# Three float32r products for each V tile, a five-slot ring, and V sums kept in PSUM

## The chip, the cores and the metric

The kernel runs on one core of a Trainium2 chip. The metric is the device time of one execution in microseconds (us); lower is better. The median of three runs of the kernel before is 3900.76 us (3898.01 to 3901.25).

## The reference, cut to what matters

One layer mixes a sequence of 512 tokens of width 2048 (an RWKV-7 group, a short convolution, an output projection w_out) and then adds a product-key expert layer with 16384 single-neuron experts. The part that the change is about is that last one:

```python
def block(args):
    xt, it, gt = args
    u = jnp.take(u_tab, it, axis=0)
    act = jax.nn.gelu(jnp.einsum('pd,pkd->pk', xt, u)) * gt
    vv = jnp.take(v_tab, it, axis=0)
    return jnp.einsum('pk,pkd->pd', act, vv)
```

Each token picks 128 experts: u_tab and v_tab are 16384 x 2048 float32 each, `it` are the picks and `gt` their gates. After it comes an RMS norm.

## The kernel before

The 512 tokens are two spans of 256. For the first span the expert layer is computed by **rows**: 512 gathers of 1 MB (one pick of each of 128 tokens), first 256 from peer_u, then 256 from peer_v, by indirect DMAs that GpSimd issues (L1690) into four buffers `gath`. VectorE takes one gathered buffer at a time: a dot product for a u row (L1199), a multiply-add onto `acc` for a v row (L1205). Buffer r is gathered again once row r is used (`row_used`). Most rows are spread over other stages of the second span, and `rows_in_segment` says how many go where in the pass that follows.

For the second span the expert layer is **dense**: all 16384 experts for 256 tokens, with a table of gates that is zero for experts not picked. The experts are 128 tiles of 128, in 16 groups of 8 (`GROUP`). A **U tile** (`u_tile`, L850) multiplies 1 MB of peer_u with the tokens: 16 matmuls of 256 columns, each recorded as two. ScalarE and VectorE make gelu of it (`d_copies`, `d_tanh`, `inner_of`, `gelu_of`), and `by_gates` multiplies a group with the gates, loaded back from memory by `load_G`. A **V tile** (`v_tile`, L869) multiplies those activations `act_g` with 1 MB of peer_v into eight PSUM banks: 8 float32 matmuls of 512 columns, each recorded as two. The banks gather over the 8 tiles of a group, and `sum_up` (L1641) then adds all eight to `x_mid` on VectorE.

The order is `TILES`: U0, U1, then U2, V0, U3, V1, ... U15, V13, V14, V15. While U1 runs, the table of gates is built too (`hots` on VectorE, L1624 and L1628; `gate_batch` on TensorE, L886; copies and stores by ScalarE): the **gate stage**. Every engine has its own program in this fixed order, with semaphores between them. SyncE issues the loads of tiles into a `ring` of three slots of 1 MB, each load behind a wait that the slot's last tile is used, and the gate loads `load_G` stand in the same queue.

float32 matmuls and float32r ones differ: where the first span's w_out stage uses float32r, the kernel splits each operand into a high part (a copy rounded to float32r, by ScalarE, L937 and L947) and a low part (the difference, by VectorE, L1215 and L1222), and adds three products, each one record: high x high, high x low, low x high (L801 to L803).

## Time and profile before

| | us |
|---|---|
| median of three runs | 3900.76 |
| the profiled execution | 3917.84 |
| its span, first to last instruction | 3916.0 |
| its dense pass from U2 to V15's last matmul | 1688 |

The span is one execution on the one core, with a mean granted TensorE clock of 0.965. The profiled execution is 17.1 us longer than the median. The page gives busy shares; the dense pass is read from timelines, windows and waits. PE is the matmul side of TensorE, PEld its weight loads, DVE is VectorE, ACT is ScalarE, POOL is GpSimd, SP is SyncE.

### The profile page before, as it was taken

How to read it: one execution, taken by the hardware profiler on the slowest of the kernel's cores; microseconds unless marked ns; L12 is line 12 of the kernel's file. 1: busy time of each engine (PE TensorE's matmuls, PEld its weight loads, DVE VectorE, ACT ScalarE, POOL GpSimd, SP SyncE). 2: the span in 40 equal slices, each digit the busy share in tenths (PEclk: the TensorE clock that was granted, in tenths of full speed). 3: DMA queues.
4: the chain of work that ended last, by engine and by line, in shares of the span. 5: the costliest groups of instructions: out<-in, count | busy, mean ns of one | idle time of the engine just before them, and what ended most of it. 6: DMA issues, size and time to landing. Idle time of an engine off the chain costs nothing.

```text
span 3916.0 us, 50182 instructions
## 1 busy us (share of the span) xinstructions
PE 3611.3 (92%) x21814; PEld 2725.6 (70%) x21814; DVE 2391.7 (61%) x3196; ACT 563.5 (14%) x812; POOL 750.0 (19%) x516
## 2 busy tenths in 40 slices
PE   8999998992999966789996889999999999999998
PEld 6899977882788865438886746666666666666653
DVE  3874643899685499846988744444454554445442
ACT  2542222000121011000003300000000000000000
POOL 0000000223211133312221122222222222222210
PEclk9999999995999978899998999999999999999999
DMA  3432244898678787887886778888888988878874
GB/s 127 149 129 88 88 151 161 317 348 307 244 293 299 259 307 284 311 322 290 322 327 256 272 298 321 318 324 316 327 329 336 351 341 323 312 281 331 327 302 153
DMA packets 177243, 1071.53 MB, mean 274 GB/s; under 512 B 16256, under 2 KB 49152, under 8 KB 49408
## 3 DMA queue, kind: packets, MB, share of 16 engines
q1 hardware_dynamic: 100992, 514.64, 35.3%
q0 software_dynamic: 73728, 536.90, 35.2%
q10 hardware_dynamic: 2304, 16.78, 1.1%
q8 instruction: 172, 2.82, 0.3%
q14 instruction: 47, 0.39, 0.0%
HBM read 1047.29 MB, written 20.97 MB: 273 GB/s over the span
## 4 chain that ended last, share of the span: by engine, by line
PE 71%; DVE 20%; DMA 4%; issue 3%; ACT 1%; POOL 0%; DVEq 0%; SPq 0%; ACTq 0%
PE bank L869 21%; PE bank L850 21%; PE bank L605 11%; DVE gath L1199 7%; PE bank L627 3%; PE bank L601 2%; PE bank L799 2%; DMA ring<-in_peer_v 2%; PE bank L602 2%; PE bank L603 2%; DMA gath<-in_peer_u,pick_i 1%; PE bank L663 1%; PE bank L664 1%; PE bank L886 1%; DVE S L1628 1%
## 5 line engine op out<-in xcount | busy, mean ns | idle before, releaser
L869 PE MATMUL bank<-ring,S 128*128 128x512 f32 x2048 | 888.9, 596 | 27.3 <-DMA ring<-in_peer_v 15.3
L850 PE MATMUL bank<-hT,ring 128*128 128x256 f32 x4096 | 887.8, 378 | 0.0
L850 PEld LDWEIGHTS bank<-hT,ring 128*128 128x128 f32 x4096 | 772.1, 189 | 116.2 <-issue 6.2
L605 PE MATMUL bank<-hT,ring 128*128 128x256 f32 (+1 forms) x3680 | 811.0, 380 | 17.8 <-DVE hT L1294 16.4
L605 PEld LDWEIGHTS bank<-hT,ring 128*128 128x128 f32 x3680 | 695.1, 190 | 122.7 <-DVE hT L1294 16.9
L869 PEld LDWEIGHTS bank<-ring,S 128*128 128x128 f32 x2048 | 390.8, 191 | 517.4 <-issue 498.0
L1205 DVE SCALAR_TENSOR_TENSOR acc<-gath,gates,acc 128x2048 f32<-128x2048 f32 x256 | 601.7, 2350 | 205.3 <-DMA gath<-in_peer_v,pick_i 194.1
L1690 POOL DMA_INDIRECT gath<-in_peer_u,pick_i x256 | 336.9, 1316 | 1722.7 <-DVE dots L1199 980.8
L1690 POOL DMA_INDIRECT gath<-in_peer_v,pick_i x256 | 412.9, 1613 | 1297.3 <-DVE acc L1205 1248.3
L1199 DVE CUSTOM_DVE_ANT_0 gath<-gath,h 128x2048 f32<-128x2048 f32 x256 | 582.8, 2291 | 60.4 <-DMA gath<-in_peer_u,pick_i 54.4
L1598 DVE SCALAR_TENSOR_TENSOR w2a<-w2a,S 128x512 f32<-128x512 f32 x64 | 44.3, 693 | 440.3 <-ACT w2a L1124 440.3
L1121 ACT ACTIVATE S<-bank 128x512 f32<-128x512 f32 x64 | 38.2, 597 | 1432.0 <-PE bank L850 1432.0
L1641 DVE TENSOR_TENSOR S<-bank,S 128x512 f32<-128x512 f32 x128 | 88.5, 692 | 215.6 <-PE bank L869 215.5
L627 PE MATMUL bank<-S 64*64 64x64 f32 x3712 | 162.9, 237 | 36.0 <-DVE hT L1433 7.7
L603 PE MATMUL bank<-acc_r,ring_r 128*128 128x258 f32 x675 | 192.0, 285 | 0.0
L627 PEld LDWEIGHTS bank<-S 64*64 64x64 f32 x3712 | 150.2, 150 | 47.3 <-DVE hT L1433 8.1
L601 PE MATMUL bank<-acc_r,h_r 128*128 128x258 f32 x450 | 138.1, 307 | 11.0 <-DVE ring_r L1215 8.8
L602 PE MATMUL bank<-hT_r,h_r 128*128 128x258 f32 x480 | 137.4, 286 | 0.0
L603 PEld LDWEIGHTS bank<-acc_r,ring_r 128*128 128x128 f32 x675 | 129.8, 192 | 0.0
L799 PE MATMUL bank<-ring,yT 128*128 128x512 f32 x256 | 114.9, 611 | 8.5 <-DVE yT L1479 5.9
L886 PE MATMUL bank<-S 128*128 128x128 f32 x512 | 65.5, 286 | 40.7 <-DVE S L1628 40.7
L799 PEld LDWEIGHTS bank<-ring,yT 128*128 128x128 f32 x256 | 49.9, 196 | 73.9 <-issue 70.6
(264 smaller groups left out, 3202.1 us busy)
## 6 DMA issues: line engine op xcount, KB each, us to landing
ring<-in_peer_uT SPq DMA_DIRECT2D x128, 1024.0 KB, 5.1
ring<-in_peer_v SPq DMA_DIRECT2D x128, 1024.0 KB, 8.7
ring<-in_w_in SPq DMA_DIRECT2D x96, 1024.0 KB, 4.9
ring<-in_wq SPq DMA_DIRECT2D x64, 1024.0 KB, 6.5
ring<-in_w_out SPq DMA_DIRECT2D x32, 1024.0 KB, 5.1
gate_scr<-yT ACTq DMA_DIRECT2D x16, 1024.0 KB, 3.9
yT<-gate_scr SPq DMA_DIRECT2D x16, 1024.0 KB, 10.8
S<-in_x SPq DMA_DIRECT2D x8, 1024.0 KB, 9.7
```

The source lines that it names most:

```text
L601: pe.matmul(out, hi, x, start=(k == 0), stop=False)
L602: pe.matmul(out, hi, hT_r[:, k * WID:(k + 1) * WID], start=False, stop=False)
L603: mm = pe.matmul(out, ring_r[:, slot, k * P:(k + 1) * P], x, start=False, stop=(k == KT - 1))
L605: mm = pe.matmul(banks[i % 4][:, 0:n], ring[:, slot, k * P:(k + 1) * P], rhs(k), start=(k == 0), stop=(k == KT - 1))
L627: mm = pe.matmul(bank[rows, h * CHUNK:(h + 1) * CHUNK], lhsT[i](h)[rows, :], rhs[i](h, q)[rows, :], start=(i == 0), stop=(i == terms - 1))
L799: mm = pe.matmul(out, y, w, start=(i == 0), stop=(i == KT - 1))
L850: mm = pe.matmul(bank[:, j % 2 * SPAN:(j % 2 + 1) * SPAN], ring[:, slot, k * P:(k + 1) * P], hT_v[:, k, PAD:PAD + SPAN], start=(k == 0), s ...
L869: mm = pe.matmul(banks[4 * b + n][:, :], act_g[g % (AHEAD + 1)][:, j * SPAN + b * P:j * SPAN + (b + 1) * P], ring[:, slot, n * 512:(n + 1) ...
L886: mm = pe.matmul(bank[:, t * NKEYS:(t + 1) * NKEYS], hot1[n % 2][:, 4 * half + t, :], hot2[n % 2][:, 4 * half + t, :], start=True, stop=True)
L1199: ins = dve.tensor_tensor_reduce(gath[:, slot, :], gath[:, slot, :], h2[:, b, :], 1.0, 0.0, ALU.mult, ALU.add, dots[:, b, k:k + 1])
L1205: ins = dve.scalar_tensor_tensor(out=acc[:, b, :], in0=gath[:, slot, :], scalar=gates[:, b, k:k + 1], in1=acc[:, b, :], op0=ALU.mult, op1= ...
L1690: pool.indirect_dma_start(gath[:, slot, :], None, A[("peer_u", "peer_v")[table]], bass.IndirectOffsetOnAxis(ap=pick_i[:, b, k:k + 1], axis ...
```

## The change

- V tiles: each of the 8 float32 matmuls becomes three float32r ones. ScalarE copies the V tile to a high part (`v_split_hi`, three buffers), VectorE writes the low part in place (`v_split_lo`), both two tiles ahead in the order (`SPLIT_AHEAD`). The activations of a group are split in four pieces (`act_split_hi`, into one buffer; `act_split_lo`).
- The ring has five slots from U2 on, the two new ones in `h2`. There is one buffer of gates in place of two.
- Six of the eight PSUM sums of V stay in banks 0 to 5 from V0 to V15. The two others (banks 6 and 7) are shared with the U tiles, and `sum_up` adds these two after each group, and all eight after the last.
- Rows: none in the gate stage and none after V12. Before, the 256 v rows were spread over U1 to V13 (29 groups), now over U2 to V12 (26 groups), and by tiles instead of pairs of tiles.

```diff
-U_ROWS_END, ROWS_END = 0, SEGMENTS.index(("V", GROUPS - 3))
+WIDE_RING = 5
...
+GATES_AT = [("U", AHEAD, GROUP - 1)] + [("U", _g + AHEAD, 1) for _g in range(1, GROUPS - AHEAD)]
+GATES_AT += [("V", _g - 1, GROUP - 2) for _g in range(GROUPS - AHEAD, GROUPS)]
+ACT_SPLIT_AT = [GATES_AT[0]] + [("U", _g + AHEAD, 2) for _g in range(1, GROUPS - AHEAD)]
+ACT_SPLIT_AT += [("V", _g - 1, GROUP - 1) for _g in range(GROUPS - AHEAD, GROUPS)]
+
+SPLIT_AHEAD = 2
+V_HI = 3
+
+
+U_ROWS_END, ROWS_END = 0, SEGMENTS.index(("V", GROUPS - 4))
...
     first, last, total = (0, U_ROWS_END, U - OWN[-1] - sum(ROWS.values())) if i <= U_ROWS_END else (
-        U_ROWS_END + 1, ROWS_END, N_ROWS - U)
-    if i > ROWS_END:
+        AHEAD, ROWS_END, N_ROWS - U)
+    if i > ROWS_END or U_ROWS_END < i < AHEAD:
         return 0
...
-        G_in = [yT_flat[:, i * D:(i + 1) * D] for i in range(2)]
+        G_in = yT_flat[:, 0:D]
+
+        act_hi_r = yT_r[:, :, :].rearrange("p k t -> p (k t)")[:, D:2 * D]
+        act_lo_r = [S_r[:, (BLOCKS + i) * D:(BLOCKS + i + 1) * D] for i in range(AHEAD + 1)]
+        v_hi_r = [S_r[:, q0 + i * D:q0 + (i + 1) * D] for i in range(V_HI)]
+        ring_of = [ring[:, i, :] for i in range(RING)] + [h2[:, i, :] for i in range(WIDE_RING - RING)]
+        ring_r_of = [ring_r[:, i, :] for i in range(RING)] + [h2_r[:, i, :] for i in range(WIDE_RING - RING)]
...
+        def acc_bank(b, n):
+
+            return banks[3 * b + n if n < 3 else 6 + b]
...
+            if m < WIDE_FROM:
+                return m, m % RING, 16 * (m // RING + 1)
+            n, slot = divmod(m - WIDE_FROM, WIDE_RING)
+            return m, slot, 16 * (n + 1 + (WIDE_FROM // RING if slot < RING else 0))
...
-                sp.wait_ge(ring_used, m - RING + 1)
+                if m < WIDE_FROM + RING:
+                    sp.wait_ge(ring_used, m - RING + 1)
+                elif m < WIDE_FROM + WIDE_RING:
+                    sp.wait_ge(row_used, U)
+                else:
+                    sp.wait_ge(ring_used, m - WIDE_RING + 1)
...
-                sp.dma_start(ring[:, slot, :], src).then_inc(ring_ready[slot], 16)
-                if (kind, g, j) == ("U", AHEAD, 2):
+                sp.dma_start(ring_of[slot], src).then_inc(ring_ready[slot], 16)
+                if (kind, g, j) == ("U", AHEAD, 4):
                     load_G(0)
-                    load_G(1)
-                if (kind, j) == ("V", 2) and g + 2 < GROUPS:
-                    load_G(g + 2)
-                if i == ROWS_END * GROUP + GROUP + 4:
+                if (kind, j) == ("V", 5) and g + 1 < GROUPS:
+                    load_G(g + 1)
...
                 _, slot, ready = ring_item(1, RING_PER_SPAN + i)
-                bank = banks[j // 2]
-                if j % 2 == 0:
-                    if g == 0:
-                        pe.wait_ge(*tile_taken(1, W_TILES + Q_TILES - 4 + j // 2))
-                    elif g <= AHEAD:
-                        pe.wait_ge(d_out, 2 * ((g - 1) * PAIRS_G + j // 2 + 1))
+                p = g * PAIRS_G + j // 2
+                bank = banks[6 + p % 2]
+                if j % 2 == 0 and p >= 2:
+                    if g > AHEAD and j < 4:
+                        pe.wait_ge(summed, 2 * (g - AHEAD - 1) + j // 2 + 1)
                     else:
-                        pe.wait_ge(summed, 8 * (g - AHEAD - 1) + j // 2 + 1)
+                        pe.wait_ge(d_out, 2 * (p - 1))
                 pe.wait_ge(ring_ready[slot], ready)
                 for k in range(KT):
-                    mm = pe.matmul(bank[:, j % 2 * SPAN:(j % 2 + 1) * SPAN], ring[:, slot, k * P:(k + 1) * P],
+                    mm = pe.matmul(bank[:, j % 2 * SPAN:(j % 2 + 1) * SPAN], ring_of[slot][:, k * P:(k + 1) * P],
                                    hT_v[:, k, PAD:PAD + SPAN], start=(k == 0), stop=(k == KT - 1))
                 mm.then_inc(ring_used, 1)
 
...
-                _, slot, ready = ring_item(1, RING_PER_SPAN + TILES.index(("V", g, j)))
-                pe.wait_ge(ring_ready[slot], ready)
-                for b in (0, 1) if j == GROUP - 1 else (1, 0):
-                    if j == 0:
-                        if b:
-                            pe.wait_ge(act_made, g + 1)
-                            if g:
-                                pe.wait_ge(summed, 8 * g)
-                            else:
-                                pe.wait_ge(gate_out, 2 * BATCHES)
-                        else:
-                            pe.wait_ge(d_out, 2 * PAIRS_G * min(g + AHEAD + 1, GROUPS))
-                    for n in range(4):
-                        mm = pe.matmul(banks[4 * b + n][:, :], act_g[g % (AHEAD + 1)][:, j * SPAN + b * P:j * SPAN + (b + 1) * P],
-                                       ring[:, slot, n * 512:(n + 1) * 512], start=(j == 0), stop=(j == GROUP - 1))
-                        if j == GROUP - 1 and (b, n) != (1, 3):
-                            mm.then_inc(v_mm, 1)
+                _, slot, _ = ring_item(1, RING_PER_SPAN + TILES.index(("V", g, j)))
+                v = g * GROUP + j
+                pe.wait_ge(v_lo_made, v + 1)
+                kept, shared = [(b, n) for b in range(BLOCKS) for n in range(3)], [(b, 3) for b in range(BLOCKS)]
+                if j == GROUP - 1:
+                    order = shared + kept if g < GROUPS - 1 else [(b, n) for b in range(BLOCKS) for n in range(4)]
+                else:
+                    order = kept + shared
+                if j % 2 == 0:
+                    pe.wait_ge(act_lo_made, g * PAIRS_G + j // 2 + 1)
+                if j == 0 and g == 0:
+                    pe.wait_ge(gate_out, 2 * BATCHES)
+                for b, n in order:
+                    if j == 0 and (b, n) == (0, 3):
+                        pe.wait_ge(d_out, 2 * PAIRS_G * min(g + AHEAD + 1, GROUPS))
+                    if j == 0 and n == 3 and g:
+                        pe.wait_ge(summed, 2 * (g - 1) + b + 1)
+                    first, last = (j == 0 and (n == 3 or g == 0)), (j == GROUP - 1 and (n == 3 or g == GROUPS - 1))
+                    ts, cs = slice(j * SPAN + b * P, j * SPAN + (b + 1) * P), slice(n * 512, (n + 1) * 512)
+                    out, v_hi = acc_bank(b, n)[:, :], v_hi_r[v % V_HI][:, cs]
+                    pe.matmul(out, act_hi_r[:, ts], v_hi, start=first, stop=False)
+                    pe.matmul(out, act_hi_r[:, ts], ring_r_of[slot][:, cs], start=False, stop=False)
+                    mm = pe.matmul(out, act_lo_r[g % (AHEAD + 1)][:, ts], v_hi, start=False, stop=last)
+                    if last and (b, n) != order[-1]:
+                        mm.then_inc(v_mm, 1)
                 mm.then_inc(ring_used, 1)
...
+                    bank = banks[m % 4]
...
-                    continue
+
+            def v_split_hi(t):
+
+                kind, g, j = TILES[t]
                 if kind == "U":
-                    for p in range(g * PAIRS_G, (g + 1) * PAIRS_G):
-                        d_copies(p)
-                        d_tanh(p)
-                if i == U_ROWS_END:
-                    gelu_tanhs(0)
-                if i == ROWS_END + 1:
+                    return
+                v = g * GROUP + j
+                _, slot, ready = ring_item(1, RING_PER_SPAN + t)
+                act.wait_ge(ring_ready[slot], ready)
+                if v >= V_HI:
+                    act.wait_ge(ring_used, tiles_used("V", *divmod(v - V_HI, GROUP)))
+                act.activation(v_hi_r[v % V_HI], ring_of[slot], ACT.Copy).then_inc(v_hi_made, 1)
+
+            def act_split_hi(g):
+
+                act.wait_ge(act_made, g + 1)
+                if g:
+                    act.wait_ge(ring_used, tiles_used("V", g - 1, GROUP - 1))
+                else:
+                    act.wait_ge(stage_stored[1], 16 * (STAGES // 2))
+                for i in range(PAIRS_G):
+                    cs = slice(i * 512, (i + 1) * 512)
+                    act.activation(act_hi_r[:, cs], act_g[g % (AHEAD + 1)][:, cs], ACT.Copy).then_inc(act_hi_made, 1)
+
+            for t in range(AHEAD * GROUP, len(TILES)):
+                kind, g, j = TILES[t]
+                if t + SPLIT_AHEAD < len(TILES):
+                    v_split_hi(t + SPLIT_AHEAD)
+                if kind == "U" and j % 2:
+                    d_copies(g * PAIRS_G + j // 2)
+                    d_tanh(g * PAIRS_G + j // 2)
+                if (kind, g, j) in ACT_SPLIT_AT:
+                    act_split_hi(ACT_SPLIT_AT.index((kind, g, j)))
+                if t == (ROWS_END + 3) * GROUP - 1:
...
+            def v_split_lo(t):
+
+                kind, g, j = TILES[t]
+                if kind == "U":
+                    return
+                v = g * GROUP + j
+                _, slot, _ = ring_item(1, RING_PER_SPAN + t)
+                dve.wait_ge(v_hi_made, v + 1)
+                dve.tensor_tensor(ring_r_of[slot], ring_of[slot], v_hi_r[v % V_HI].bitcast(F32), ALU.subtract)\
+                   .then_inc(v_lo_made, 1)
+
+            def act_split_lo(g):
+
+                for i in range(PAIRS_G):
+                    cs = slice(i * 512, (i + 1) * 512)
+                    dve.wait_ge(act_hi_made, g * PAIRS_G + i + 1)
+                    dve.tensor_tensor(act_lo_r[g % (AHEAD + 1)][:, cs], act_g[g % (AHEAD + 1)][:, cs],
+                                      act_hi_r[:, cs].bitcast(F32), ALU.subtract).then_inc(act_lo_made, 1)
...
-                for i in range(8):
-                    b, n = divmod(i, 4)
+                every = [(b, n) for b in range(BLOCKS) for n in range(4)]
+                for i, (b, n) in enumerate(every if g == GROUPS - 1 else [(0, 3), (1, 3)]):
                     if i < 7:
-                        dve.wait_ge(v_mm, 7 * g + i + 1)
+                        dve.wait_ge(v_mm, 2 * g + i + 1)
                     else:
                         dve.wait_ge(ring_used, tiles_used("V", g, GROUP - 1))
                     cs = slice(n * 512, (n + 1) * 512)
-                    dve.tensor_tensor(x_mid[:, b, cs], banks[i][:, :], x_mid[:, b, cs], ALU.add).then_inc(summed, 1)
+                    dve.tensor_tensor(x_mid[:, b, cs], acc_bank(b, n)[:, :], x_mid[:, b, cs], ALU.add).then_inc(summed, 1)
...
+            for t in range(AHEAD * GROUP, len(TILES)):
+                kind, g, j = TILES[t]
+                if t + SPLIT_AHEAD < len(TILES):
+                    v_split_lo(t + SPLIT_AHEAD)
+                if kind == "U" and j % 2:
+                    inner_of(g * PAIRS_G + j // 2)
+                    gelu_of(g * PAIRS_G + j // 2)
+                if (kind, g, j) in GATES_AT:
+                    by_gates(GATES_AT.index((kind, g, j)))
+                rows(rows_in_segment(t // GROUP, j, GROUP))
+                if (kind, j) == ("V", GROUP - 1):
                     sum_up(g)
-                if i == U_ROWS_END:
-                    gelus(0)
-                if i == ROWS_END + 1:
+                if (kind, g, j) in ACT_SPLIT_AT:
+                    act_split_lo(ACT_SPLIT_AT.index((kind, g, j)))
+                if t == (ROWS_END + 3) * GROUP - 1:
                     final(0)
```

On VectorE, in one V group in the middle of the pass. Before: 11 v rows (`acc`), the eight sums of the group, the gates of the next one (L1615), and the next U group's gelu and rows.

```order
L1205 SCALAR_TENSOR_TENSOR acc<-gath,gates,acc 128x2048 x11
L1641 TENSOR_TENSOR S<-bank,S 128x512 x8
L1615 TENSOR_TENSOR S<-S,yT 128x2048
L1598 SCALAR_TENSOR_TENSOR w2a<-w2a,S 128x512
L1607 SCALAR_TENSOR_TENSOR S<-w2a,S 128x512
L1205 SCALAR_TENSOR_TENSOR acc<-gath,gates,acc 128x2048 x2
L1598 SCALAR_TENSOR_TENSOR w2a<-w2a,S 128x512
L1607 SCALAR_TENSOR_TENSOR S<-w2a,S 128x512
```

After (L1270 is a row, L1691 a low part of a V tile whose slot is in `ring` or in `h2`, L1725 a sum), the last part of such a V group and its two sums:

```order
L1691 TENSOR_TENSOR ring_r<-ring,S_r 128x2048
L1270 SCALAR_TENSOR_TENSOR acc<-gath,gates,acc 128x2048
L1691 TENSOR_TENSOR ring_r<-ring,S_r 128x2048
L1270 SCALAR_TENSOR_TENSOR acc<-gath,gates,acc 128x2048
L1691 TENSOR_TENSOR ring_r<-ring,S_r 128x2048
L1270 SCALAR_TENSOR_TENSOR acc<-gath,gates,acc 128x2048 x2
L1691 TENSOR_TENSOR h_r<-h,S_r 128x2048
L1270 SCALAR_TENSOR_TENSOR acc<-gath,gates,acc 128x2048
L1691 TENSOR_TENSOR h_r<-h,S_r 128x2048
L1270 SCALAR_TENSOR_TENSOR acc<-gath,gates,acc 128x2048 x3
L1725 TENSOR_TENSOR S<-bank,S 128x512 x2
L1270 SCALAR_TENSOR_TENSOR acc<-gath,gates,acc 128x2048 x2
```

Low parts of V tiles now stand between the rows, and the sums that release the next U group stand behind the rows of the last three tiles.

On ScalarE, whose queue held nothing in a V group before, from the last U tiles to the next gelu. L1212 is the high part of a V tile, L1162 to L1170 belong to a pair of U tiles:

```order
L1170 ACTIVATE w2a<-w2a 128x512
L1212 ACTIVATE S_r<-h 128x2048
L1212 ACTIVATE S_r<-ring 128x2048
L1162 ACTIVATE S<-bank 128x512
L1165 ACTIVATE w2a<-bank 128x512
L1170 ACTIVATE w2a<-w2a 128x512
L1212 ACTIVATE S_r<-ring 128x2048 x2
L1212 ACTIVATE S_r<-h 128x2048 x2
L1212 ACTIVATE S_r<-ring 128x2048 x2
L1162 ACTIVATE S<-bank 128x512
```

The high parts of the first two V tiles are made ahead of the last U pair's copies (L1162), the other six behind its tanh (L1170).

## Rows read from the trace of the kernel before

**Rows 1.** The page: the span and the busy time of the engines.

```profile
span 3916.0 us, 50182 instructions
PE 3611.3 (92%) x21814; PEld 2725.6 (70%) x21814; DVE 2391.7 (61%) x3196; ACT 563.5 (14%) x812; POOL 750.0 (19%) x516
```

**Rows 2.** Timeline of TensorE, 3500 to 3700 us: start, length, instructions of one group.

```profile
3517.40 55.10 PE L869 MATMUL bank<-ring,S 128*128 128x512 f32 x128
3572.33 55.42 PE L850 MATMUL bank<-hT,ring 128*128 128x256 f32 x256
3627.59 55.10 PE L869 MATMUL bank<-ring,S 128*128 128x512 f32 x128
```

**Rows 3.** Waits of TensorE, 2217 to 3905 us: total, times, longest (us).

```profile
PE bank L869 <- DMA ring<-in_peer_v: 15.3, 4, 7.6
PE bank L869 <- issue: 10.3, 1, 10.3
PE bank L869 <- DVE S L1641: 1.8, 2, 0.9
```

**Rows 4.** Windows: length; busy and count of PE, PEld, DVE, ACT, POOL; clock; DMA share; GB/s.

```profile
2346.60:3682.50 1335.90, 1325.46 (x4609) 872.14 (x4608) 653.55 (x417) 82.32 (x144) 341.69 (x212) 1.00 0.84 327
2760.00:2770.00 10.00, 10.00 (x25) 4.43 (x24) 5.00 (x3) 0.00 (x0) 1.87 (x2) 1.00 1.01 421
2970.00:2980.00 10.00, 10.00 (x25) 4.50 (x24) 4.70 (x2) 0.00 (x0) 1.87 (x2) 1.00 1.01 420
2980.00:2990.00 10.00, 10.00 (x24) 4.37 (x24) 6.54 (x3) 0.00 (x0) 1.87 (x2) 1.00 1.01 422
```

**Rows 5.** Timeline of TensorE in the first span's w_out stage, 598 to 606 us.

```profile
599.98 0.39 PE L801 MATMUL bank<-gath_r,acc_r 128*128 128x512 f32 x1
600.21 0.39 PE L802 MATMUL bank<-ring_r,acc_r 128*128 128x512 f32 x1
600.43 0.39 PE L803 MATMUL bank<-gath_r,yT_r 128*128 128x512 f32 x1
...
605.42 0.39 PE L801 MATMUL bank<-gath_r,acc_r 128*128 128x512 f32 x1
```

**Rows 6.** DVE and ACT groups by line: count, busy us, mean ns, idle before.

```profile
L1205 DVE SCALAR_TENSOR_TENSOR acc<-gath,gates,acc 128x2048 f32<-128x2048 f32 x256 | 601.7, 2350 | 205.3 <-DMA gath<-in_peer_v,pick_i 194.1 <-DVE acc L1205 0.9
L1215 DVE TENSOR_TENSOR ring_r<-ring,h_r 128x2048 fp32r<-128x2048 f32 x30 | 68.7, 2292 | 17.4 <-ACT h_r L937 16.7
L1641 DVE TENSOR_TENSOR S<-bank,S 128x512 f32<-128x512 f32 x128 | 88.5, 692 | 215.6 <-PE bank L869 215.5
L937 ACT ACTIVATE h_r<-ring 128x2048 fp32r<-128x2048 f32 x30 | 57.4, 1917 | 71.2 <-DMA ring<-in_w_in 66.2 <-PE bank L603 5.0
```

**Rows 7.** Timeline of VectorE while the gates are built.

```profile
2111.41 2.35 DVE L1205 SCALAR_TENSOR_TENSOR acc<-gath,gates,acc 128x2048 f32<-128x2048 f32 x1
...
2121.81 1.23 DVE L1624 TENSOR_TENSOR S<-S,con 128x1024 f32<-128x1024 f32 x1 [1.67 <-PE bank L886]
```

**Rows 8.** Timeline of all engines at the first V group's start.

```profile
2272.53 0.60 ACT L1121 ACTIVATE S<-bank 128x512 f32<-128x512 f32 x1 [11.34 <-PE bank L850]
...
2275.04 0.69 DVE L1607 SCALAR_TENSOR_TENSOR S<-w2a,S 128x512 f32<-128x512 f32 x1 [0.69 <-ACT w2a L1129]
...
2280.38 2.28 DVE L1615 TENSOR_TENSOR S<-S,yT 128x2048 f32<-128x2048 f32 x1
...
2282.76 22.82 PE L869 MATMUL bank<-ring,S 128*128 128x512 f32 x48 [10.27 <-issue]
```

**Rows 9.** Timeline of POOL and VectorE, 2954 to 2980 us, in a V group.

```profile
2959.56 3.01 POOL L1690 DMA_INDIRECT gath<-in_peer_v,pick_i  x1 [9.56 <-DVE acc L1205]
2968.14 0.94 POOL L1690 DMA_INDIRECT gath<-in_peer_v,pick_i  x1 [0.30 <-issue]
...
2970.39 2.35 DVE L1205 SCALAR_TENSOR_TENSOR acc<-gath,gates,acc 128x2048 f32<-128x2048 f32 x1 [3.37 <-DMA gath<-in_peer_v,pick_i]
2975.41 2.35 DVE L1205 SCALAR_TENSOR_TENSOR acc<-gath,gates,acc 128x2048 f32<-128x2048 f32 x1 [2.67 <-DMA gath<-in_peer_v,pick_i]
```

**Rows 10.** DMA issues of the page: KB each, median us from issue to landing.

```profile
ring<-in_peer_v SPq DMA_DIRECT2D x128, 1024.0 KB, 8.7
yT<-gate_scr SPq DMA_DIRECT2D x16, 1024.0 KB, 10.8
gath<-in_peer_v,pick_i POOLq DMA_INDIRECT x256, 12.1
```

**Rows 11.** Windows at TensorE's longest DMA wait (columns as in group 4).

```profile
3418.00:3426.00 8.00, 0.74 (x1) 0.50 (x2) 3.57 (x2) 0.00 (x0) 1.33 (x2) 0.62 1.02 424
3426.00:3440.00 14.00, 14.00 (x29) 6.04 (x28) 10.54 (x5) 0.00 (x0) 8.58 (x5) 0.85 0.92 372
```

More of the change, by code:

```diff
@@ L399, in hymba @@
         lora_loaded = sem("lora_loaded")
-        ring_ready = [sem(f"ring_ready{i}") for i in range(RING)]
+        ring_ready = [sem(f"ring_ready{i}") for i in range(WIDE_RING)]
         ring_used = sem("ring_used")
@@ L433, in hymba @@
         stage_stored = [sem(f"stage_stored{i}") for i in range(2)]
-        G_loaded = [sem(f"G_loaded{i}") for i in range(2)]
+        G_loaded = sem("G_loaded")
+        v_hi_made, v_lo_made = sem("v_hi_made"), sem("v_lo_made")
+        act_hi_made, act_lo_made = sem("act_hi_made"), sem("act_lo_made")
         d_out, tanh_out = sem("d_out"), sem("tanh_out")
@@ L497, in load_G @@
             def load_G(g):
-                for i in range(2):
-                    sp.wait_ge(stage_stored[i], 16 * (STAGES // 2))
-                if g >= 2:
-                    sp.wait_ge(act_made, g - 1)
-                sp.dma_start(G_in[g % 2].rearrange("p (s n) -> p s n", s=STAGES),
+                if g == 0:
+                    for i in range(2):
+                        sp.wait_ge(stage_stored[i], 16 * (STAGES // 2))
+                else:
+                    sp.wait_ge(act_made, g)
+                sp.dma_start(G_in.rearrange("p (s n) -> p s n", s=STAGES),
                              A["gate_scr"][:, :, g * GROUP * STAGE:(g + 1) * GROUP * STAGE].rearrange("s p n -> p s n"))\
-                  .then_inc(G_loaded[g % 2], 16)
+                  .then_inc(G_loaded, 16)
             def load_gain():
@@ L879, in gate_batch @@
                     m = 2 * n + half
-                    bank = banks[4 + m % 4]
+                    bank = banks[m % 4]
                     if m >= 4:
@@ L891, in _ @@
                 u_tile(0, j)
-            pe.wait_ge(score_out, 2 * SIDES)
+            for i in range(4):
+                pe.wait_ge(*tile_taken(1, W_TILES + Q_TILES - 1 - i))
             pe.wait_ge(pick, PICK_SPAN + TK_SPAN[1] + len(GATES) + 1)
@@ L895, in _ @@
                 for b in range(BLOCKS):
-                    mm = pe.transpose(banks[4 + a][:, b * P:(b + 1) * P], by_token[:, a, b, :], ident)
+                    mm = pe.transpose(banks[a][:, b * P:(b + 1) * P], by_token[:, a, b, :], ident)
                 mm.then_inc(turned3, 1)
@@ L1141, in _ @@
                 act.wait_ge(turned3, a + 1)
-                act.activation(by_pick_T[:, a, :], banks[4 + a][:, 0:SPAN], ACT.Copy).then_inc(turned3_out, 1)
+                act.activation(by_pick_T[:, a, :], banks[a][:, 0:SPAN], ACT.Copy).then_inc(turned3_out, 1)
             if U_ROWS_END == 0:
@@ L1154, in _ @@
                         act.activation(by_e[:, 4 * q:4 * q + 4, :],
-                                       banks[4 + q][:, :].rearrange("p (t e) -> p t e", t=4), ACT.Copy).then_inc(gate_out, 1)
+                                       banks[q][:, :].rearrange("p (t e) -> p t e", t=4), ACT.Copy).then_inc(gate_out, 1)
                     act.wait_ge(gate_out, 4 * s + 4)
@@ L1159, in _ @@
                     d_tanh(PAIRS_G + j // 2)
[L1160 to L1162 removed]
+            def v_split_hi(t):
+                kind, g, j = TILES[t]
                 if kind == "U":
[L1164 to L1169 removed]
+                    return
[9 more added lines that the diff above has]
+                    act.wait_ge(ring_used, tiles_used("V", g - 1, GROUP - 1))
+                else:
+                    act.wait_ge(stage_stored[1], 16 * (STAGES // 2))
[12 more added lines that the diff above has]
+                if t == (ROWS_END + 3) * GROUP - 1:
                     final_roots(0)
```

33 lines of the change are left out of this document (9 added, 24 removed).

## The prediction

> **What bounds the kernel now.** The page gives TensorE as 92% busy [rows 1], but a mean over stages says little, so I read the dense pass alone. In TensorE's timeline a V group starts at 3517.40, a U group at 3572.33 and the next V group at 3627.59: 54.93 us and 55.26 us, with no gap between them [rows 2]. The waits over U2 to V15 add to 27.4 us of 1688: 15.3 on four loads of V tiles, 10.3 at the start of V0 (called issue there; what is late is shown below), 1.8 on sums [rows 3]. So TensorE's own work sets the pace, and a faster V tile shortens the chain until something else is late. The windows say what is near: from 2346.6 to 3682.5 the DMA engines carry 327 GB/s at a share of 0.84, VectorE is busy 653.55 of 1335.9 us (49%), ScalarE 6%. Inside V groups the DMA engines are full, at 420 to 422 GB/s [rows 4].
>
> **V tiles.** A V group costs 54.93 us for 64 float32 products, 0.858 each. In the w_out stage float32r products of the same shape (128x512) start at 599.98 and 605.42 with 24 steps between them: 0.2267 us each [rows 5]. A V group becomes 192 of these, 43.5 us, or 5.44 per tile in place of 6.87. The saving is 11.4 us a group, 182.7 over 16. Weight loads lie under the products in those rows, and the starts are evenly spaced. Upper bound of the price: if three products cost what the float32 one does, this term is nil.
>
> **What VectorE gets.** A low part of a V tile is 2.29 us (the same shape, L1215), a row 2.35 (L1205), an operation of 128x512 0.69 (L1641); a high part on ScalarE is 1.92 (L937) [rows 6]. A group pair (eight U tiles and eight V tiles, 55.3 + 43.5 = 98.8 us) holds 256/26 = 9.85 rows in each half, 1.23 per tile. VectorE's work in a pair: 19.7 rows, 46.3; eight low parts, 18.3; eight gelu steps, 5.5; the gates, 2.3; four low pieces of the activations, 2.8; two sums, 1.4 in place of 5.5. That is 76.6 us, 78%: no bound by its mean. In the V half, however, a tile asks 2.29 + 1.23 x 2.35 = 5.2 us, and with about 0.1 for waits 5.3, of TensorE's 5.44. That is no slack. ScalarE's 15.3 us of high parts in a V half are harmless.
>
> **Gate stage.** Eight rows leave it. After a row (2111.41) VectorE still waits 1.67 us for TensorE's gate products before its next hot table (2121.81) [rows 7]: the row was free there. I count 0 for taking it away; upper bound of a gain 8 x 2.35 = 19 us. The rows come back in the pass, where they are not free.
>
> **Start of V0.** The last U pair ends at 2272.5; the copy, gelu (L1607, until 2275.7), two rows, then the gates (L1615, 2280.38 to 2282.66), and TensorE starts at 2282.76, after 10.27 us [rows 8]. Now the gates stand ahead of the rows, but behind them come a piece of high part (0.6), one row and the low piece (0.69): 3.2 + 2.3 + 2.4 + 0.7 and the semaphores, 8.7 us, a gain of 1.5. The other first tiles of groups have their splits made six tiles earlier, except V14 and V15, where the one high buffer is free only when the group before ends: 0.6 + 0.69 and two semaphores, 1.5 in place of 0.9 each. The first span's norm now falls in V14 and puts the third tile's split late by about 1.4 us, and the eight last sums (0.69) are as slow as the banks that feed them (0.68): 0.2. Together +3.
>
> **End of a V group, where the stall goes.** U tiles and two V sums share banks 6 and 7. So a U group may start only when `sum_up` has taken bank 6, and in VectorE's queue that stands behind the rows of the last three V tiles. Walk VectorE from the end of a U group at 0: gelu ready at 3.2 (as at V0), rows until 6.2, then six times low part and rows, 5.3 each, until 38.0, two tiles' rows until 44.0, the sum 44.7. TensorE wants the bank at 43.5: a stall of 1.2 us per group even if every row is there. The low parts come in time: that of tile 2 at 8.5 against 10.9, that of tile 7 at 35 against 38.1.
>
> Are the rows there? In full V groups now two rows start at 2970.39 and 2975.41, 5.02 us apart, VectorE having waited 2.67 for the gather [rows 9]; over 2970 to 2990 VectorE's 11.24 us are 4.8 rows, 4.2 each [rows 4]. With four buffers that is a cycle of 16.7 to 20.1 us, in which landing takes 12.1 [rows 10]. The V half will ask for a row each 5.44/1.23 = 4.42 us, a cycle of 17.7. Four rows are waiting at its start; the other 5.85 come at 4.2 (no delay) to 5.02 (0.6 late each, 3.5 in all). I take 2.9, near the upper end, because the gather's issue on POOL takes 0.94 us beside an idle VectorE and 3.01 beside its rows (2959.56 in [rows 9]), and VectorE will hardly idle. The Trainium skill has a cause for this (SBUF — State Buffer, "SBUF: two separate sides"): VectorE operations with two SBUF inputs and GpSimd ones that read SBUF take one port pair in turn, and the loser blocks. The low parts are such operations.
>
> The gates of the next group, 1 MB (`yT<-gate_scr` in [rows 10]), are loaded inside the V half too: at 421 GB/s 2.5 us of DMA time, of which I charge 0.9. So a group's end stalls 1.2 + 2.9 + 0.9 = 5.0 us. A stall costs more than itself: after the wait of 7.6 us the window 3426 to 3440 had a clock of 0.85, so 2.1 us of its 14 were lost at the half level [rows 11]. At 5 us some stalls will do that; I add 0.5. For the 13 groups with rows: +71.5 us (bounds: 13 x 1.2 = 16 and 13 x 12 = 156).
>
> **Ring.** The four waits on V tiles cost 15.3 us and about 4 of clock. Five slots put two more loads, 11 us of V tiles, ahead of TensorE. A V half moves 8 + 9.85 + 1 = 18.85 MB of 1.0486, 19.8 in 43.5 us, where 421 GB/s carry 18.3: the two extra slots cover the difference of 3.5 us, and the U half (18.7 MB of its own and the 1.5 owed in 55.3 us, 365 GB/s) fills them again. I count -12 of -19. A page of the Trainium skill speaks against the change here (DMA: Bandwidth & Descriptors, "Specifications"): it limits one core to about 358 GB/s from HBM. A pair's 38.5 MB would then take 107.5 us, 8.7 more than 98.8, and 13 pairs 113 us in place of my 71.5. The windows of 420 to 422 GB/s contradict it on this core [rows 4].
>
> **The sum.** -182.7 - 1.5 + 3 + 71.5 - 12 = -121.7. The profiled execution is 3917.8, so 3796; it was 17.1 above the median 3900.8, so the median to expect is **3779 us**. A difference of 0.2%, 8 us, is about what this measurement can tell from no change.
>
> **Rivals.**
> - *Hidden (25%).* Gathers keep up at 4.2 us a row and the stall is only the 1.2 of the queue: 3779 - 56 = 3723. For it: 4.2 on average now. Against: the row of 5.02 and POOL's 3.01.
> - *Transfers bound the V half (20%).* The loads of two more slots stand in the engines beside the gathers. Each MB is 2.5 us at 421 GB/s, so a gather lands 5 us later: cycle 25, 6.3 us a row, 7.7 a tile with rows. The half is up to 18 us longer, less four waiting rows at 1.8 each: 11, and 2.1 of clock: 13 x 13.1 = 170 in place of 71.5, 3878. By the page's 358 GB/s it would be 3820.
> - *Slower (6%).* Gathers don't wait behind the low parts, but add to them: a buffer is free only after VectorE's turn, and a tile costs 2.29 + 1.23 x 5.02 = 8.5 us, a V half 24 us more than its products: 13 x 26.3 = 342, 4050. It decides from 193/13 = 14.9 us a group on. Against it: gathers run while VectorE does other work, as U groups show, and four are always under way.
> - *No gain from the products (4%).* If a triple takes 0.858 here and the waits stay small, 3779 + 183 - 72 = 3890, just under the old time. Against it: 0.2267 in the same kernel.
> - My forecast of 3.5 to 8 us a group, 3753 to 3812: 45%.
>
> **Range.** 3718 to 3865 leaves out the slower case, the no-gain case, and the outer part of the transfer case. Faster by over 0.2%: the first two rivals, the forecast and half of the no-gain case, 0.92. Same 0.02, slower 0.06.
>
> **What the profile after would show.** V products start each 0.227 us, an undisturbed V group lasts 43.5. TensorE waits, under the U line, on VectorE's sum (L1725), 13 times some 5 us; waits on low parts (L1691) would mean that VectorE falls behind earlier. VectorE's wait for gathers stays near 190 us or falls. The gate stage keeps its length. V0 starts 8.7 us after U2. The prediction is wrong if TensorE waits longest on DMA, if the sum's wait is under 2 us, or if products are spaced wider.

## The result and the profile after

The changed kernel takes 3846.8 us (median of four runs, 3842.4 to 3849.9) against 3901.0 before: a ratio of 0.985, 95% interval 0.9833 to 0.9866, 54 us less. I had forecast 3779, 122 less. The time is in the range, but less than half of the forecast gain came.

The page after, span and engines, then the groups of TensorE that answer to L850 (now L882) and L869 (now L908 to L910; columns: line, engine, operation, shapes, count, then busy us, mean ns of one, then idle time before and its releaser):

```profile
span 3847.7 us, 52712 instructions
PE 3469.6 (90%) x22838; PEld 2940.3 (76%) x22838; DVE 2644.8 (69%) x3298; ACT 838.4 (22%) x1004; POOL 842.1 (22%) x516
...
L882 PE MATMUL bank<-hT,ring 128*128 128x256 f32 x2656 | 598.5, 387 | 43.7 <-DVE S L1725 43.7
...
L908 PE MATMUL bank<-S_r,yT_r 128*128 128x512 f32 x1024 | 404.2, 395 | 19.8 <-issue 8.4
L910 PE MATMUL bank<-S_r 128*128 128x512 f32 x1024 | 400.2, 391 | 0.0
L882 PE MATMUL bank<-hT,h 128*128 128x256 f32 x1440 | 328.6, 389 | 38.0 <-DVE S L1725 38.0
```

The same groups on the page before:

```profile
L869 PE MATMUL bank<-ring,S 128*128 128x512 f32 x2048 | 888.9, 596 | 27.3 <-DMA ring<-in_peer_v 15.3
L850 PE MATMUL bank<-hT,ring 128*128 128x256 f32 x4096 | 887.8, 378 | 0.0
```

U tiles, which never waited before, wait for VectorE's sum. TensorE's waits in the dense pass (2222 to 3837 us; total, times, longest), to be read against [rows 3]:

```profile
PE bank L882 <- DVE S L1725: 81.7, 13, 10.1
PE bank L908 <- issue: 8.4, 1, 8.4
PE bank L908 <- DVE ring_r L1691: 5.1, 3, 2.8
PE bank L908 <- DVE S_r L1699: 3.2, 2, 1.6
PE bank L908 <- DVE h_r L1691: 3.1, 2, 1.9
```

13 waits for the sum, one at the end of each V group with rows, 6.3 us on average. In TensorE's timeline U2 starts at 2221.97 and the last V product ends at 3836.67: the dense pass is 1614.7 us in place of 1687.8, 73.1 less. U2 itself starts 4.8 us later than before (2217.1), so the two profiled executions differ by 68.3 us (3917.8 and 3849.5), and the medians by 54. The 73.1 add up so. A V group without a stall takes 43.7 us (54.93 before), which is -179.4 over 16; V5 starts at 2829.98, its last product at 2873.48, and its products follow each other after 0.23 us (rows of TensorE's timeline; the fourth shows the stall behind them):

```profile
2830.63 0.39 PE L910 MATMUL bank<-S_r 128*128 128x512 f32 x1
2830.86 0.40 PE L908 MATMUL bank<-S_r,yT_r 128*128 128x512 f32 x1
...
2873.48 0.39 PE L910 MATMUL bank<-S_r 128*128 128x512 f32 x1
2881.01 1.22 PE L882 MATMUL bank<-hT,ring 128*128 128x256 f32 x2 [7.14 <-DVE S L1725]
```

Waits are 101.5 in place of 27.4: +74.1. What is left over, each kernel's pass less its undisturbed groups and its waits, is 40.1 in place of 7.9: +32.2, and most of it is clock, as these windows show it (length; busy and count of PE, PEld, DVE, ACT, POOL; clock; DMA share; GB/s):

```profile
2771.00:2781.00 10.00, 9.14 (x29) 7.57 (x30) 3.75 (x4) 0.00 (x0) 1.88 (x2) 0.66 1.01 421
2781.00:2830.00 49.00, 49.00 (x230) 42.83 (x228) 30.44 (x21) 10.94 (x15) 15.79 (x7) 1.00 0.78 293
2829.90:2873.90 44.00, 43.97 (x194) 36.06 (x193) 37.43 (x19) 13.13 (x9) 20.85 (x10) 1.00 1.02 402
```

Around the wait of 7.07 us that ended at 2771.9 the granted clock falls to the lower of its two levels (1.2 GHz in place of 2.4; 0.66 is the mean over the window) and is full again in the next window; that U group takes 58.5 us from its first start to its last end, against 55.4 for an undisturbed one. In the V half the DMA share is 1.02. Here is what makes its sum late, first on VectorE, then on ScalarE (start, length, instruction, idle before):

```profile
2853.80 2.34 DVE L1270 SCALAR_TENSOR_TENSOR acc<-gath,gates,acc 128x2048 f32<-128x2048 f32 x1
2859.78 2.29 DVE L1691 TENSOR_TENSOR h_r<-h,S_r 128x2048 fp32r<-128x2048 f32 x1 [3.63 <-ACT S_r L1212]
2861.98 2.35 DVE L1270 SCALAR_TENSOR_TENSOR acc<-gath,gates,acc 128x2048 f32<-128x2048 f32 x1
2864.75 2.29 DVE L1691 TENSOR_TENSOR ring_r<-ring,S_r 128x2048 fp32r<-128x2048 f32 x1 [0.42 <-ACT S_r L1212]
2866.96 4.80 DVE L1270 SCALAR_TENSOR_TENSOR acc<-gath,gates,acc 128x2048 f32<-128x2048 f32 x2
2873.03 2.35 DVE L1270 SCALAR_TENSOR_TENSOR acc<-gath,gates,acc 128x2048 f32<-128x2048 f32 x1 [1.27 <-DMA gath<-in_peer_v,pick_i]
2878.00 2.35 DVE L1270 SCALAR_TENSOR_TENSOR acc<-gath,gates,acc 128x2048 f32<-128x2048 f32 x1 [2.62 <-DMA gath<-in_peer_v,pick_i]
2880.27 1.28 DVE L1725 TENSOR_TENSOR S<-bank,S 128x512 f32<-128x512 f32 x2
```

```profile
2857.82 1.92 ACT L1212 ACTIVATE S_r<-h 128x2048 fp32r<-128x2048 f32 x1 [9.13 <-DMA h<-in_peer_v]
```

VectorE lost 7.9 us: 4.0 on high parts whose tiles had not landed, 3.9 on gathers. TensorE's V products ended at 2873.9; it waited 7.14 us for the sum behind the last row. This V half is a usual one: by VectorE's timeline over all 13, it lost 51 us on high parts and 56 on gathers, 3.9 and 4.3 a half.

Which tiles are late is no accident. ScalarE's waits for a V tile, 161 us in 27 waits, are all on the seventh and eighth tile of a group, 122 of them on the seventh. In SyncE's queue the load of the seventh stands right behind the load of the gates (`load_G`, L532). In this V half it is issued at 2841.26 and its high part starts at 2857.82, 16.6 us later, where a V tile lands after 7.8 us in the median:

```profile
2836.20 0.43 SPq L532 DMA_DIRECT2D yT<-gate_scr  x1
2841.26 3.03 SPq L601 DMA_DIRECT2D h<-in_peer_v  x1
```

In the kernel before, the load of the gates stands behind the third V tile, and all four of TensorE's waits on V tiles are on the fourth.

### The profile page after: what moved, and what is told of

Read it like the earlier page. It is cut to its first block, busy times and chain, and to the rows that moved or that the text cites. A ratio compares the mean times of both kernels' runs of the same rounds, so it can differ in the third digit from the quotient of the medians.

```text
span 3847.7 us, 52712 instructions
## 1 busy us (share of the span) xinstructions
PE 3469.6 (90%) x22838; PEld 2940.3 (76%) x22838; DVE 2644.8 (69%) x3298; ACT 838.4 (22%) x1004; POOL 842.1 (22%) x516
## 4 chain that ended last, share of the span: by engine, by line
PE 58%; DVE 23%; DMA 12%; issue 5%; ACT 2%; POOL 0%; DVEq 0%; SPq 0%; POOLq 0%; ACTq 0%
PE bank L882 22%; PE bank L638 12%; DVE gath L1264 7%; DMA gath<-in_peer_v,pick_i 5%; PE bank L660 4%; DMA ring<-in_peer_v 3%; DVE acc L1270 2%; PE bank L634 2%; PE bank L832 2%; PE bank L908 2%; PE bank L910 2%; PE bank L909 2%; PE bank L635 2%; PE bank L636 2%; DMA gath<-in_peer_u,pick_i 1%
## 5 line engine op out<-in xcount | busy, mean ns | idle before, releaser
L638 PEld LDWEIGHTS bank<-hT,ring 128*128 128x128 f32 x3680 | 695.1, 190 | 122.6 <-DVE hT L1359 16.9
L1270 DVE SCALAR_TENSOR_TENSOR acc<-gath,gates,acc 128x2048 f32<-128x2048 f32 x256 | 601.3, 2349 | 86.1 <-DMA gath<-in_peer_v,pick_i 78.3
L882 PE MATMUL bank<-hT,ring 128*128 128x256 f32 x2656 | 598.5, 387 | 43.7 <-DVE S L1725 43.7
L882 PEld LDWEIGHTS bank<-hT,ring 128*128 128x128 f32 x2656 | 513.0, 194 | 123.4 <-DVE S L1725 47.1
L908 PE MATMUL bank<-S_r,yT_r 128*128 128x512 f32 x1024 | 404.2, 395 | 19.8 <-issue 8.4
L910 PE MATMUL bank<-S_r 128*128 128x512 f32 x1024 | 400.2, 391 | 0.0
L882 PE MATMUL bank<-hT,h 128*128 128x256 f32 x1440 | 328.6, 389 | 38.0 <-DVE S L1725 38.0
L882 PEld LDWEIGHTS bank<-hT,h 128*128 128x128 f32 x1440 | 280.8, 195 | 82.6 <-DVE S L1725 40.1
L908 PEld LDWEIGHTS bank<-S_r,yT_r 128*128 128x128 f32 x1024 | 193.3, 189 | 63.8 <-issue 12.8
L909 PE MATMUL bank<-ring_r,yT_r 128*128 128x512 f32 x616 | 240.4, 390 | 0.0
L910 PEld LDWEIGHTS bank<-S_r 128*128 128x128 f32 x1024 | 193.5, 189 | 40.6
L1162 ACT ACTIVATE S<-bank 128x512 f32<-128x512 f32 x64 | 38.2, 597 | 849.3 <-PE bank L882 849.3
L1691 DVE TENSOR_TENSOR ring_r<-ring,S_r 128x2048 fp32r<-128x2048 f32 x77 | 176.1, 2289 | 57.9 <-ACT S_r L1212 57.9
L1212 ACT ACTIVATE S_r<-ring 128x2048 fp32r<-128x2048 f32 x77 | 146.5, 1911 | 196.2 <-DMA ring<-in_peer_v 100.7
```

Of the source, the lines that this page charges most:

```text
L638: mm = pe.matmul(banks[i % 4][:, 0:n], ring[:, slot, k * P:(k + 1) * P], rhs(k), start=(k == 0), stop=(k == KT - 1))
L882: mm = pe.matmul(bank[:, j % 2 * SPAN:(j % 2 + 1) * SPAN], ring_of[slot][:, k * P:(k + 1) * P], hT_v[:, k, PAD:PAD + SPAN], start=(k == 0) ...
L908: pe.matmul(out, act_hi_r[:, ts], v_hi, start=first, stop=False)
L909: pe.matmul(out, act_hi_r[:, ts], ring_r_of[slot][:, cs], start=False, stop=False)
L910: mm = pe.matmul(out, act_lo_r[g % (AHEAD + 1)][:, ts], v_hi, start=False, stop=last)
L1212: act.activation(v_hi_r[v % V_HI], ring_of[slot], ACT.Copy).then_inc(v_hi_made, 1)
```

## Experiments

The median of the kernel before, taken again beside each set of runs, was 3901 us with the change and 3906 to 3909 later. A difference between two sets is therefore given by the times and, where it matters, by the ratios to before, which take that drift out.

**Leave out the gathers, or most of a row.** Two kernels, one execution each, for two theories of the stall: Q, that VectorE's own queue ends too late, and T, that transfers come too late. The first leaves out the gathers of peer_v and VectorE's wait for them:

```diff
-                dve.wait_ge(gathered[slot], 16 * (n + 1))
+                if table == 0:
+                    dve.wait_ge(gathered[slot], 16 * (n + 1))
...
-            for r in range(N_ROWS):
+            for r in range(U):
```

> Leaves out the 256 gathers of peer_v; VectorE still does its 256 v rows on what lies in the buffers, so its queue is as long as before, and 268 MB of transfers are gone. Theory Q (VectorE's own queue in a V half sets the end: rows and low parts take 5.3 us a tile of 5.44, and the sum stands behind them): the wait of the U groups for the sum stays at 1 to 3 us each, 13 to 40 in all, since VectorE's walk alone gives 1.2; about 3765 us. Theory T (the transfers of a V half, 19.8 MB in 43.5 us, make tiles and gathers late): the waits for the sum and for high parts are gone, and with them the clock losses; 3846.8 - 82 - 33 - 11 = about 3720.

3728.0 us. The waits for the sum are 1.3 us in all, those for low parts 1.1. These are theory T's figures, nearly all; theory Q's floor of 1.2 us a group does not exist. VectorE does the same work, and its rows and low parts follow each other 2.26 and 2.20 us apart, not the 2.35 and 2.29 of their durations, so that a tile asks 5.0 us and not my 5.3. The gates are still loaded as before, but ScalarE waits only twice for a V tile, 9 us in all: their load makes a tile late only beside the gathers.

The second leaves out 1984 of the 2048 columns of each v row:

```diff
-                    ins = dve.scalar_tensor_tensor(out=acc[:, b, :], in0=gath[:, slot, :], scalar=gates[:, b, k:k + 1],
-                                                   in1=acc[:, b, :], op0=ALU.mult, op1=ALU.add)
+                    cs = slice(0, 64)
+                    ins = dve.scalar_tensor_tensor(out=acc[:, b, cs], in0=gath[:, slot, cs], scalar=gates[:, b, k:k + 1],
+                                                   in1=acc[:, b, cs], op0=ALU.mult, op1=ALU.add)
```

> The v rows are computed on 64 of 2048 columns (the rest of each is left out); all gathers are made. VectorE's row falls from 2.35 us to about 0.1, the transfers stay. Theory Q: no stall at the end of V groups, about 3720 us. Theory T: a row still waits for its gather, and the sum stands behind it; the wait for the sum stays above 3 us a group (40 in all), about 3790 or more.

3763.9 us, and neither theory as it stands: the sum's wait is 0.5 us in all, as Q says, but transfers still cost TensorE 31 us, now as waits on low parts. The profile's waits (PE, then DVE):

```profile
PE bank L908 <- DVE ring_r L1692: 21.6, 9, 3.5
PE bank L908 <- DVE h_r L1692: 9.6, 3, 5.1
...
PE bank L882 <- DVE S L1726: 0.5, 1, 0.5
```

```profile
DVE acc L1271 <- DMA gath<-in_peer_v,pick_i: 101.1, 27, 6.4
```

So the stall at the sum takes both: transfers that come late, and rows long enough that VectorE has no time to make it good before the sum.

**Move the sum ahead of the last tile's rows.**

```diff
-                rows(rows_in_segment(t // GROUP, j, GROUP))
                 if (kind, j) == ("V", GROUP - 1):
                     sum_up(g)
+                rows(rows_in_segment(t // GROUP, j, GROUP))
```

> One line moved: in the last V tile of a group the two sums stand ahead of that tile's rows (1.23 on average, each with a gather wait 3.5 to 5 us). Both theories: the wait for the sum shrinks from 6.3 us to 1 to 2. If only the queue's order was at fault (Q), nothing comes back elsewhere: 3847 - 13 x (5 + 2.5 of clock) = about 3750. If transfers are short over the whole V half (T), a part comes back as waits on low parts or at the next group: 3785 to 3820.

3754.9 us, ratio to before 0.9603 (0.9585 to 0.9622): 92 us less than the change by the times, 96 by the ratios, from the place of two operations in a queue. Its waits for the sum:

```profile
PE bank L882 <- DVE S L1725: 17.1, 7, 3.1
PE bank L908 <- issue: 8.4, 1, 8.4
PE bank L908 <- DVE ring_r L1691: 7.9, 5, 2.3
```

That is 64.6 us of waits less on the sum and about 2 more on low parts. The dense pass is 1525.6 us, 89 less than with the change, and the rest of it is clock: four of the seven U groups that still wait (1.9 to 3.1 us) take 55.5 us again. What the transfers owe does not come back elsewhere, as Q had it.

**Deal the rows in the ratio of 13 to 7,** some 12.8 to a U group and 6.9 to a V group, by a weight in `rows_in_segment`:

```diff
+    if i >= AHEAD:
+        wu, wv = 13, 7
+        n = (last - first + 1) // 2 * parts * (wu + wv)
+        done = (i - first) // 2 * parts * (wu + wv) + ((i - first) % 2) * parts * wu
+        mine = wv if (i - first) % 2 else wu
+        return (done + (part + 1) * mine) * total // n - (done + part * mine) * total // n
```

> Rows dealt 13 to a U group and 6.7 to a V group in place of 9.85 to each; all work stays. The V half then asks 2.29 + 0.84 x 2.35 = 4.3 us a tile of VectorE and moves 16.5 MB in place of 19.8, below what 421 GB/s carry in 43.5 us (18.3). Both theories expect the wait for the sum to fall under 1.5 us a group: 3847 - 13 x (5 + 2.5) = about 3745. If the whole pair is short of DMA time instead (38.5 MB in 98.8 us is 93% of 421 GB/s), waits move to the U half and it is 3790 or more.

3752.7 us, ratio 0.9601 (0.9584 to 0.9619). The waits for the sum are 5.3 us in all, VectorE's waits for gathers 2.3 in place of 78.3. Waits on low parts rose from 8 to 17.5, and 16.5 of these are on the seventh tile of a V group: the tiles behind the load of the gates are left. Both repairs together:

> Both mended placements together: 13 rows to a U group and 6.7 to a V group, and the two sums ahead of the last tile's rows. Alone they gave 3753 and 3755, with 5.3 and 17.1 us of waits for the sum left and 17.5 and 10.5 on low parts. Together the waits for the sum go (5 us and little clock), the waits on low parts stay: 3745, not below 3728, which the kernel without gathers took.

3739.7 us, ratio 0.9572 (0.9555 to 0.9589), no wait for the sum, 15.4 us on low parts.

**Undo one part at a time.** First three ring slots:

```diff
-WIDE_RING = 5
+WIDE_RING = 3
```

> One part of the change undone: three ring slots in the dense pass in place of five, all else as changed. If the lead of the loads matters (they land up to 16 us after their issue in a full V half), high parts come later, and with the split two tiles ahead and three slots a tile's load starts only when the tile three before it is used: 16.3 us ahead of its own product, of which landing takes 9 to 16. Then waits on low parts appear in every V half: 3847 + 16 groups x 5 = about 3925. If two slots more only put the loads in the gathers' way (my transfer rival), three slots are faster: 3820 or less.

3941.6 us, ratio 1.0081 (1.0064 to 1.0098): without the two slots the change would be a loss. They are worth 95 us by the times, 90 by the ratios. TensorE waits 46 times for low parts, and 61 us of its waits are on the seventh tile of a V group; ScalarE waits 110 times for a tile:

```profile
PE bank L908 <- DVE ring_r L1691: 109.4, 46, 10.1
PE bank L882 <- DVE S L1725: 26.8, 13, 5.6
```

```profile
ACT S_r L1212 <- DMA ring<-in_peer_v: 552.5, 110, 13.9
```

That is against my transfer rival, which had the two slots in the gathers' way. Next the rows in the gate stage:

```diff
-        AHEAD, ROWS_END, N_ROWS - U)
-    if i > ROWS_END or U_ROWS_END < i < AHEAD:
+        U_ROWS_END + 1, ROWS_END, N_ROWS - U)
+    if i > ROWS_END:
```

> One part undone: the v rows start in the gate stage again (27 groups instead of 26, 9.48 rows a group in place of 9.85), all else as changed. If rows in the gate stage are free (1.67 us of slack beside one row a tile), the stage keeps its length and each V half loses 0.37 rows, 5 in all at 2.35 to 5 us of stall each: 3847 - 12 to 25 = 3822 to 3835. If they delay the stage, 3847 or more.

3839.3 us, ratio 0.9819 (0.9802 to 0.9836), against 0.985 (0.9833 to 0.9866) with the change: 8 us by the times and 12 by the ratios, where 12 to 25 were expected. The intervals touch, so even that is not settled. The gate stage, from U0 to U2, takes 214.9 us with its rows and 214.6 without (216.2 before): they are free there. The wait for the sum stays at 82.4 us. Then all eight sums after each group:

```diff
-                for i, (b, n) in enumerate(every if g == GROUPS - 1 else [(0, 3), (1, 3)]):
+                if g < GROUPS - 1:
+                    every = [(0, 3), (1, 3)] + [(b, n) for b in range(BLOCKS) for n in range(3)]
+                for i, (b, n) in enumerate(every):
```

(with the semaphore counts of `v_mm` and `summed` to match, and `start` at each group's first tile).

> One part undone: all eight PSUM sums are added to x_mid after every group (the two shared ones first), none is kept, all else as changed. Six more operations of 0.69 us stand behind the two that release the U group, in a U half where VectorE has room. If only the place of the first two matters: 3847 to 3855. If VectorE's load matters anywhere in the pair, +4.1 us x 15 = 62: 3909.

3849.8 us, ratio 0.9855 (0.9836 to 0.9873): the same. Keeping six sums in PSUM is worth nothing here by itself. Last, V tiles as float32 products, with no splits and no waits for them:

```diff
...
-                    pe.matmul(out, act_hi_r[:, ts], v_hi, start=first, stop=False)
-                    pe.matmul(out, act_hi_r[:, ts], ring_r_of[slot][:, cs], start=False, stop=False)
-                    mm = pe.matmul(out, act_lo_r[g % (AHEAD + 1)][:, ts], v_hi, start=False, stop=last)
+                    mm = pe.matmul(acc_bank(b, n)[:, :], act_g[g % (AHEAD + 1)][:, ts], ring_of[slot][:, cs],
+                                   start=first, stop=last)
```

> Three parts of the change without the fourth: five slots, six kept sums and no rows in the gate stage, but V tiles stay one float32 product per bank, with no splits. TensorE's work is then that of before (54.9 us a V group), so the gain can only come from waits: of the 27 us of waits plus 6 of clock before, the ring removes up to 19 and the 0.9 us between V13, V14 and V15 go. VectorE has room and the sum is not late. 3880 to 3900; more than 3901 would mean that one of the three parts costs time by itself.

3926.5 us, ratio 1.0044 (1.0027 to 1.0062): a miss, as I expected 3880 to 3900. The other parts of the change cost some 17 us together. Waits on V tiles are 25.5 us with five slots, where before had 15.3 with three, all ten of them on the seventh tile of a group:

```profile
PE bank L906 <- DMA ring<-in_peer_v: 17.3, 6, 5.0
PE bank L906 <- DMA h<-in_peer_v: 8.2, 4, 3.7
```

Two kernels ask why; both take f32_v and put the rows back in the gate stage, the second with three slots too.

> f32_v with its v rows spread from the gate stage on (27 groups). f32_v was 0.44% slower than before and waited 25.5 us for V tiles where before waited 15.3. If the rows taken out of the gate stage are the cause (9.85 gathers in a V half in place of 8.8 before), most of that comes back: 3926 - 8 to 17 = 3910 to 3918. If not, 3926 stays and the ring or the kept sums are to blame.

3912.8 us, ratio 1.0017 (0.9997 to 1.0037), no difference to before that can be told. In its profiled execution V tiles are waited for 6.4 us, and the dense pass takes 1670.2 us, against 1699.7 in f32_v and 1687.8 before. This points to the rows that left the gate stage as most of the cost; the two intervals overlap and the passes are of one execution each, so it isn't settled.

> f32_gate with three ring slots: of the change only the kept sums, the single gate buffer and the placement by tiles are left. If two slots more are of no use to float32 tiles (each takes 6.9 us, and the load of the third ahead has 13.7 us to land), this equals f32_gate within 8 us. If they hurt by standing before the gathers, it is faster, about 3905. If they help, slower, 3925 or more.

4055.7 us, ratio 1.0391 (1.0369 to 1.0414), far past all three guesses. Its dense pass has 131.0 us of waits on V tiles, 13 of them, each on the seventh tile of a group. In SyncE's queue the load of the gates stands right ahead of that tile's, and lands slowly (KB each, median us to landing; 10.8 in [rows 10]):

```profile
ring<-in_peer_v SPq DMA_DIRECT2D x91, 1024.0 KB, 9.5
yT<-gate_scr SPq DMA_DIRECT2D x12, 1024.0 KB, 28.9
```

The timelines of SyncE's queue and of TensorE show it in one V group:

```profile
2424.64 0.43 SPq L532 DMA_DIRECT2D yT<-gate_scr  x1
2431.13 18.49 SPq L601 DMA_DIRECT2D ring<-in_peer_v  x2
```

```profile
2456.82 16.71 PE L906 MATMUL bank<-ring,S 128*128 128x512 f32 x32 [11.99 <-DMA ring<-in_peer_v]
```

The load of the seventh tile, issued at 2431.13, is what TensorE waits for until 2456.82. The change moved the load of the gates from behind the third V tile to behind the sixth; five slots cover most of it here, three do not. Every wait is on the tile behind it, but no run moved this load alone, so why it costs more there than in its old place stays open.

**A better version:** u13_sum with one row a tile back in the gate stage and the low pieces of the activations ahead of rows.

> u13_sum with eight v rows back in the gate stage (one a tile, in VectorE's slack there) and the low pieces of the activations ahead of the rows. 248 rows are left for the pass, 0.3 fewer a group; V0 starts 2.4 us sooner, behind one row less. Waits for gathers and low parts shrink by a few us: 3739.7 - 2.4 - 8 rows x 0.5 = about 3733, and not slower than 3740.

3735.7 us, ratio 0.9566 (0.9541 to 0.9592). The wait at V0 fell from 8.6 to 6.9 us. It cannot be told from u13_sum (3739.7), and is within 8 us of the one execution without gathers.

## Why the prediction was off

- **V tiles, right.** Forecast -182.7, measured -179.4: products start 0.227 us apart at full speed, as in the w_out stage.
- **Where the stall goes, right.** 13 waits under the U line on L1725, at the ends of V groups with rows.
- **End of a V group, the step that failed.** I had 5.0 us of wait and 0.5 of clock, 71.5 in all; measured were 6.3 and some 2.5, 81.7 and about 33 in U groups, together 115. That is 43 of the 49 us by which the dense pass missed the forecast. Part by part:
  - *The queue's floor, 1.2: none* (no_gather), since I added durations where starts follow closer.
  - *Gathers, 2.9:* VectorE lost 4.3 a V half on them.
  - *The load of the gates, 0.9:* I priced it by the 2.5 us that its bytes take. But the two V tiles loaded behind it come late, and through their high parts cost VectorE 3.9 a half. I had ruled late tiles out, since the low parts seemed in time.
  - *Clock, 0.5:* taken from one row, whose 2.1 us I spread over all groups; waits of 7 us cost about 3 each.

  Of these 8.2 us a half 6.3 reach TensorE. That the waits for transfers make the sum late is shown by no_gather; that the rows ahead of it are needed for that, by thin_rows, sum_first and u13.
- **Ring, right in size, incomplete in its reason.** I counted -12 for five slots. In the two profiled executions the waits on V tiles of 15.3 us became waits on low parts of 7.2 in the V halves with rows, and the lower clock in V groups costs 5.4 us in place of 8.8: 11.5 us less together. I counted the bytes of a whole V half, while all these waits, before and after, stand at the one or two tiles behind the load of the gates. The slots are needed: without them 3941.6.
- **Gate stage, right that rows were free there:** the stage kept its length. Their return is inside the forecast only as 9.85 rows a half in place of 8.8, with no term of its own: 8 to 12 us in the change and 11 to 14 between f32_v and f32_gate, neither clear of its interval.
- **Start of V0, right:** 8.4 us, forecast 8.7. V14 and V15: 1.6 each, forecast 1.5, and one wait of 1.1 on a low part.
- **The base.** The profiled execution of before was 17 us above its median and that of after 3, and I subtracted the same 17 from both. So of 68 us between the profiles only 54 appear in the medians. The 17 us are hardly in the stages ahead of U0: the profiled execution of before reached U0 at 2000.9 us, sooner than any of the other 13 traces did (2001.1 to 2016.7). They may lie in the four waits on V tiles, which the usual execution need not have; no other trace of that kernel is there to show it. If so, the -12 for the ring is no gain of the median.
- **Rivals.** The hidden and the no-gain case did not come; the slower one neither, as rows and low parts overlap their gathers. The transfer rival had the right resource and the wrong lever: the V half's transfers are late by 8 us, but five slots help. A half cost 8.8 us in all, between my 5.5 and its 13.1. The 358 GB/s that the Trainium skill gives as a core's limit from HBM (DMA: Bandwidth & Descriptors, "Specifications") did not bind here: the DMA engines moved 402 GB/s over a whole V half after. POOL's gathers of peer_v average 1.97 us an issue after, 1.61 before, and 1.13 in thin_rows. What the Trainium skill says of the shared port (SBUF — State Buffer, "SBUF: two separate sides") fits that. But u13, at 2.07, has next to no wait for gathers, so slow issues alone do not make the stall.

## What to carry to other kernels

When a faster engine moves the bound, look in each in-order queue for the operation that releases it, and for everything optional that stands ahead: here two sums of 0.7 us behind rows that wait for gathers cost 92 us, more than the 54 that the change gained. Ask also which tile is waited for: here it was each time the one whose load stands behind a load in short pieces, and that can't be seen from bytes or from a sum of waits. Deal optional work by what each stretch has left of VectorE and DMA time, not evenly. And judge a part of a change in the company it will have: five slots look optional next to the kernel before, which ran with three, but are worth some 90 us in the change, where the load of the gates has moved too, and 143 with float32 V tiles and that load moved.
